# The scatter stages of a two-block transformer kernel: VectorE reads its ramp of 0 to 127 from a PSUM bank

**Profile.** The page is one execution under the profiler, slowest core; times in us unless marked ns, Lnnn a source line. Parts: engine busy times, 40 slices in busy tenths (PEclk is TensorE's granted clock), DMA queues, the critical chain, the costliest instruction groups (busy, mean ns, idle before and its releaser), DMA issues. The chain is left out here.

```text
span 3461.9 us, 64291 instructions
## 1 busy us (share of the span) xinstructions
PE 3236.0 (93%) x20806; PEld 2905.8 (84%) x20806; DVE 2233.9 (65%) x4469; ACT 1789.3 (52%) x3672; POOL 1171.9 (34%) x1216
## 2 busy tenths in 40 slices
PE   7997899998899998998899999998889889999997
PEld 7987898998589876897789999987579868899997
DVE  7965687788677462688645555565558784555555
ACT  5556545447544454456544444455545564444443
POOL 2234021225112004186653333310306786233332
PEclk9999999999999999999999999998999999999999
DMA  5540587883178553451355555554044315555554
GB/s 179 181 151 15 190 323 270 309 326 129 67 262 298 169 185 116 143 178 42 116 176 188 187 184 189 185 170 156 7 149 162 109 49 194 170 188 187 184 189 154
DMA packets 163282, 590.83 MB, mean 171 GB/s; under 512 B 18628, under 2 KB 19268, under 8 KB 162888
## 3 DMA queue, kind: packets, MB, share of 16 engines
q1 hardware_dynamic: 143984, 521.95, 45.3%
q10 hardware_dynamic: 19160, 67.18, 5.1%
HBM read 588.00 MB, written 1.06 MB: 170 GB/s over the span
## 5 line engine op out<-in xcount | busy, mean ns | idle before, releaser
L319 PEld LDWEIGHTS ps<-hT,parts 128*128 128x128 f32 x12864 | 1598.4, 194 | 80.4 <-DVE parts L143 37.9
L319 PE MATMUL ps<-hT,parts 128*128 128x256 f32 x12864 | 1614.9, 285 | 50.0 <-DVE parts L143 28.4
L143 DVE TENSOR_TENSOR parts<-ring,parts 128x512 fp32r<-128x512 f32 x1752 | 1166.5, 700 | 534.6 <-ACT parts L138 525.3
L138 ACT ACTIVATE parts<-ring 128x512 fp32r<-128x512 f32 x1930 | 1153.8, 627 | 555.0 <-PE ps L319 528.3
L319 PE MATMUL ps<-parts,gatedT 128*128 128x512 f32 x4128 | 988.6, 392 | 7.6 <-DVE parts L143 7.6
L319 PEld LDWEIGHTS ps<-parts,gatedT 128*128 128x128 f32 x4128 | 762.3, 189 | 156.2 <-POOL gatedT L1057 7.9
L1193 POOL TENSOR_TENSOR gatedT<-acted,iota 128x256 fp32r<-128x256 f32 x264 | 167.0, 633 | 1397.9 <-PE ps L319 1183.9
L1164 ACT ACTIVATE acted<-ps 128x256 f32<-128x256 f32 x264 | 101.4, 384 | 588.5 <-PE ps L319 588.4
L143 POOL TENSOR_TENSOR parts<-ring,parts 128x512 fp32r<-128x512 f32 x178 | 227.7, 1303 | 372.4 <-ACT parts L138 371.3
L1196 POOL TENSOR_TENSOR gatedT<-acted,gatedT 128x256 fp32r<-128x256 f32 x264 | 313.2, 1186 | 20.8
L1177 DVE TENSOR_TENSOR acted<-acted,big 128x256 f32<-128x256 f32 x176 | 75.0, 426 | 360.5 <-ACT acted L1164 360.5
(11 more groups left out here) (341 smaller groups left out, 2127.3 us busy)
## 6 DMA issues: line engine op xcount, KB each, us to landing
ring<-wts SPq DMA_DIRECT2D x965, 512.0 KB, 3.4
big<-mod_wts ACTq DMA_DIRECT2D x112, 512.0 KB, 4.8
big<-rows SPq DMA_DIRECT2D x15, 512.0 KB, 5.3
big<-mod_bias ACTq DMA_DIRECT2D x14, 512.0 KB, 4.2
big<-mod_rows SPq DMA_DIRECT2D x4, 512.0 KB, 5.0
big<-peer_keys SPq DMA_DIRECT2D x2, 1024.0 KB, 4.7
x<-x_in SPq DMA_DIRECT2D x1, 1024.0 KB, 5.1
big<-s_bc ACTq DMA_DIRECT2D x4, 256.0 KB, 3.1
```

The costliest lines, as they stand in the source:

```text
L138: act.activation(self.part(n, half, 0), self.raw(n, half), ACT.Copy).then_inc(self.hi_done, 1)
L143: v.tensor_tensor(self.part(n, half, 1), self.raw(n, half), self.part(n, half, 0).bitcast(F32), ALU.subtract).then_inc(self.lo_done, 1)
L319: last = pe.matmul(out, a(x), b(y), start=start and x + y == 0, stop=stop and x == 1)
```

**Starting point.**

| what | value |
|---|---|
| median of 3 runs | 3466.17 us (3465.26 to 3466.66) |
| profiled execution, its own time | 3463.82 us |
| span of the profiled execution | 3461.9 us |
| busy share of the span: PE, DVE, ACT, POOL | 93%, 65%, 52%, 34% |
| scatter stage, first comparison to last `weigh`, layer 0 | 1579.0 to 1673.2 us |
| scatter stage, first comparison to last `weigh`, layer 1 | 2737.6 to 2830.0 us |

**Reference program.**

```python
def peer(h, w_q, sub_keys, u_tab, v_tab):
    ...
        i1 = jnp.take_along_axis(si[:, :, 0], ci // PEER_TOPK, axis=-1)
        i2 = jnp.take_along_axis(si[:, :, 1], ci % PEER_TOPK, axis=-1)
        eidx = i1 * PEER_NKEYS + i2
        w = jax.nn.softmax(cv, axis=-1)
        u = u_tab[eidx]
        a = jax.nn.gelu(jnp.einsum('td,thkd->thk', xc, u, preferred_element_type=f32)) * w
        return jnp.einsum('thk,thkd->td', a.astype(v_tab.dtype), v_tab[eidx])
```

**Change tried.** The scatter stage gets a semaphore `placed`. At its start VectorE copies the ramp from SBUF into columns 0 to 127 of PSUM bank 7, which the stage doesn't use otherwise, and waits for that copy. In all 64 groups VectorE's comparison and its two tensor-scalar instructions then read the ramp from there. `second` gets the ramp as an argument: GpSimd goes on reading `k.iota` in SBUF, and so does ScalarE.

```diff
-    with stage(k, "first second_v second_p second_a far scattered act_stored weighted") as (s, block):
+    with stage(k, "placed first second_v second_p second_a far scattered act_stored weighted") as (s, block):
...
-        def second(eng, g, b, qs):
+        iota = k.ps[:, 7, 0:P]
+
+        def second(eng, src, g, b, qs):
             for q in qs:
                 t = g * 4 + q
-                last = eng.tensor_scalar(one2[:, b, q, :], k.iota[:, :], pick_at(1, t), pick_at(2, t), ALU.is_equal, ALU.mult)
+                last = eng.tensor_scalar(one2[:, b, q, :], src, pick_at(1, t), pick_at(2, t), ALU.is_equal, ALU.mult)
...
-                v.tensor_tensor(one1[:, b], bc(k.iota[:, :].unsqueeze(1), [P, 4, P]), bc(t4.unsqueeze(2), [P, 4, P]),
+                v.tensor_tensor(one1[:, b], bc(iota.unsqueeze(1), [P, 4, P]), bc(t4.unsqueeze(2), [P, 4, P]),
                                 ALU.is_equal).then_inc(s["first"], 1)
-                second(v, g, b, ON_VECTOR).then_inc(s["second_v"], 1)
+                second(v, iota, g, b, ON_VECTOR).then_inc(s["second_v"], 1)
...
+            v.tensor_copy(iota, k.iota[:, :]).then_inc(s["placed"], 1)
+            v.wait_ge(s["placed"], 1)
             rounds(v, groups, 4, group)
...
-                second(pool, g, b, ON_GPSIMD).then_inc(s["second_p"], 1)
+                second(pool, k.iota[:, :], g, b, ON_GPSIMD).then_inc(s["second_p"], 1)
```

**Effect.** The kernel needs nearly the same time, 0.22% more.

The changed kernel takes 3474.51 us (median of 12 runs, 3472.96 to 3475.62) against 3466.41 for the kernel before (12 runs, 3462.85 to 3468.55). The ratio is 1.0022, with a 95% interval of 1.0015 to 1.0030: slower by 8.1 us, where 9 had been forecast.

A forecast was written before the change was run, and what follows sets the result against it. VectorE's own work, with the TensorE cycle 0.10 us above it per two groups, was taken to bound the scatter stages. Steady part 8.5 plus copy and head 0.4, say 9 us, gave 3475.2 us, range 3468.5 to 3480.

The forecast's parts named there:

- The reading of the bound: Scatter stages, steady part: two limits 0.10 us apart per two groups, VectorE's own work and just above it the TensorE cycle.
- VectorE's row of work: Scatter stages: VectorE's comparison, tensor-scalar pair and weighing, unhindered 0.605 + 0.51 + 0.23 = 1.345 us a group before the change.
- the way through TensorE: Scatter stages: cycle from comparison through pair and TensorE's products back, 2.79 us for two groups before, 2.77 after, no longer binding.
- the loop's turn: Layer 0 scatter loop: next comparison 0.85 us after the pair's start, covered by the new group's 0.87; otherwise +3.3 us.
- The term that decides: VectorE's two tensor-scalars reading PSUM: 0.32 us each from start to start against 0.255, adding 0.13 us a group.
- The group: One steady scatter group after the change: 0.605 + 0.64 + 0.23 = 1.475 us, taken as 1.48, against 1.413 and 1.400.
- the steady part: Groups 5 to 63 of both layers' scatter stages: 3.9 and 4.6 us longer, together 8.5 us.
- The copy and the head: Start of each scatter stage: ramp copy, its wait and first groups, +0.4 us for both stages, bounds -0.5 and +1.5.
- The total: Whole kernel: 8.5 + 0.4 = 8.9, say 9 us added to the median, 3475.2 us or +0.26%.
- The faster one: Rival, scatter groups: longer tensor-scalars cost nothing from start to start, 1.345 us a group, 7.1 us less, 3459; chance 0.07.
- The fixed price for reading PSUM: Rival, VectorE's scatter instructions: each PSUM read costs a fixed 0.075 us as bound, 26 us more, 3501; chance 0.06.
- the third: Rival, scatter stages: the change doesn't free GpSimd; a pair drawn out every other group adds 3.5 us, 3479; chance 0.07.

**Why the prediction was right.**

**The reading of the bound** held in the main. VectorE's row of work was the limit to watch, GpSimd's own shorter time was worth nothing except through VectorE, and the way through TensorE fell behind: after the change the comparison follows the weighing by 0.23 in every steady group, with no wait left in it.

Three readings behind it were less exact, and they matter for the rivals, not for the forecast. Of the 0.10 us by which the two groups of the earlier trace rows exceed VectorE's shortest row, 0.06 stands in that row itself (the pair drawn out to 0.57 for 0.51) and only 0.03 is a wait for TensorE (0.26 for 0.23). Not all that lay above 1.345 came from GpSimd: leaving it out gives 1.349 in layer 1 but 1.382 in layer 0, where the loop's turn remains. And the earlier trace rows don't show what happens whenever GpSimd starts ahead of the comparison. It does so in the earlier trace rows as well and takes 1.3; it is 0.06 us ahead there, for 0.41 in the earlier trace rows, where the comparison starts at 1593.64.

**The term that decides**, two tensor-scalars at 0.32 from start to start and 0.405 long, was measured at 0.32 and 0.402. The prices came from line 623 and from the slopes of the earlier trace rows, and the run with half the elements shows that the slope was the right reading. The comparison was taken at 0.605 and is 0.60.

**The group** was forecast at 1.48 and is 1.467. The four parts came out 0.008 shorter together than the 1.475 of the sum, and 1.48 had been taken for that 1.475. This is the difference between the steady part's forecast 8.5 us and its 7.0. As the prediction said, a hundredth here is 1.2 us.

**The copy and the head** were taken at +0.4 for both stages, and came to +0.1 in layer 0 and +0.2 in layer 1. The copy takes 0.29 us for the 0.28 worked out, and TensorE's first product in layer 0 starts at 1580.76 for the 1580.79 forecast. **The loop's turn** was said to be covered by the longer group and is: all steady groups after the change take 1.467. In layer 0 the turn adds 0.15 from the weighing to the next comparison with no tensor-scalar reading PSUM, some 0.02 with one, and nothing with two.

**The total** is nearer to the forecast than its terms are. The stages explain some 7.3 us, and the medians lie 8.1 apart. The interval of the ratio, some 5 to 10 us, holds both; that the medians come nearer to the 9 than the stages do is luck.

**The rivals.** The faster one, a pair that costs nothing from start to start, is refuted by the 0.64. The fixed price for reading PSUM is refuted by the run with half the elements and by the comparison's 0.60, the same from PSUM as from SBUF. The Trainium skill (VectorE: DVE Perf Modes, section on the TRN2 errata) has such a price, 58 cycles from SBUF and 120 from PSUM; these two measurements speak against that difference, and they decide here. GpSimd was freed, against the third. What that rival overlooked is that the comparison, too, can be the one that is drawn out.

**What to carry to other kernels.**

Price an operand's move for each instruction that reads it: of the two moved here, the two-input comparison lost nothing and freed GpSimd, and the one-input tensor-scalars lost half their rate. The half that is free is worth taking by itself, though it gains little (3461 against 3467 before, ratio 0.9980 to 0.9998). An engine that runs without a gap is judged by its times from start to start, and relief for an engine that nobody waits for counts only by what it no longer does to the one that is waited for.

**What the runs showed of the hardware that was not expected.**

The hindrance between VectorE's comparison and GpSimd's tensor-scalar, both reading SBUF, goes both ways, and unevenly. GpSimd 0.06 us ahead of the comparison took 1.32 for 0.79, and the comparison its usual 0.69. With GpSimd 0.23 ahead, in the kernel in which only the tensor-scalars read PSUM, GpSimd took 0.79 and the comparison 0.75 for 0.68. The kernel before already has both outcomes, at the same lead of 0.17 to 0.18 us:

```profile
1599.00 1.36 POOL L2298 TENSOR_SCALAR tmp<-iota,pickT 128x128 f32<-128x128 f32 x1
1599.17 0.68 DVE L2309 TENSOR_TENSOR tmp<-iota,pickT 128x512 f32<-128x512 f32 x1
...
1642.73 0.79 POOL L2298 TENSOR_SCALAR tmp<-iota,pickT 128x128 f32<-128x128 f32 x1
1642.91 0.81 DVE L2309 TENSOR_TENSOR tmp<-iota,pickT 128x512 f32<-128x512 f32 x1
```

In ten of the 58 steady groups of layer 0 it is the comparison that is drawn out, to between 0.81 and 0.84 us. So neither who begins first nor by how much settles it, and what does stays open. The costs differ: some 0.5 us on GpSimd's side, 0.07 to 0.16 on VectorE's.

The turn of a loop of four groups cost VectorE 0.15 us in layer 0 (0.38 from start to start for 0.23) and 0.02 or less in layer 1, with the same code, in the kernel in which only the comparison reads PSUM.
